# Rotary angles one down projection sooner, and eight identity products ahead of the feed-forward's first products

### Which function is being tuned?

```python
def rope_tables_2(positions):
    inv_freq = 1.0 / (ROPE_THETA_2 ** (jnp.arange(0, MLA_ROPE, 2) / MLA_ROPE))
    ang = positions.astype(jnp.float32)[..., None] * inv_freq
    return jnp.cos(ang), jnp.sin(ang)

def conv_ffn(h, up, conv_w, conv_b, down):
    u = causal_depthwise_conv(h @ up, conv_w, conv_b)
    g, val = jnp.split(u, 2, axis=-1)
    return (jax.nn.silu(g) * val) @ down

def second_block(...):
    cos, sin = rope_tables_2(positions)
    for i in range(2):
        mix = ssd_mixer(h, ...) if i == 0 else mla_attention(h, ..., *shared_kv, cos, sin)
        h = layer_norm(DN_ALPHA * h + mix, ln_mix_g[i], ln_mix_b[i])
        ff = conv_ffn(h, ffn_up[i], ffn_conv_w[i], ffn_conv_b[i], ffn_down[i])
        h = layer_norm(DN_ALPHA * h + ff, ln_ffn_g[i], ln_ffn_b[i])
        if i == 0:
            shared_kv = mla_shared_kv(h, ..., cos, sin)
```

### Which lines change?

The angles are worked out ahead of the first down projection of the same feed-forward in place of the second. As the second up projection uses the temporaries `tmp` in between, the reduced angles are kept in `positions` (the loaded position numbers, no longer needed) and in `cb[:, 0, :]`, and ACT reads them there. Besides, where the mixer is the SSD (`dense.ahead`), TensorE does eight products of the identity with a 128 by 512 tile, behind the wait for the weights and ahead of the wait for the rows, into the PSUM bank that the first product then clears.

```diff
@@ class Crossing
+        WARM = 8
@@ head_products
             if half == 0:
                 for k, _ in parts:
                     pe.wait_ge(s.lo_done, k + 1)
+                if self.dense.ahead:
+                    for _ in range(self.WARM):
+                        pe.matmul(parts[0][1], ident_r, bh[:, 0, :], start=True, stop=True)
@@ class Latents
         q_scale = oss
+        reduced = (positions[:].bitcast(F32), cb[:, 0, :])
@@ Latents.scalar
-            act.activation(self.sin, tmp[:, 2, :], ACT.Sin).then_inc(s.tab_done, 1)
+            act.activation(self.sin, self.reduced[0], ACT.Sin).then_inc(s.tab_done, 1)
             act.wait_ge(s.ang_done, 16)
-            act.activation(self.cos, tmp[:, 3, :], ACT.Sin).then_inc(s.tab_done, 1)
+            act.activation(self.cos, self.reduced[1], ACT.Sin).then_inc(s.tab_done, 1)
@@ Latents.angles
-                r = tmp[:, 2 + fn, :]
+                r = Latents.reduced[fn]
@@ the steps of a feed-forward
-                d.first_work = Latents.angles if layer == 0 and half == 1 else None
+                d.first_work = Latents.angles if layer == 0 and half == 0 else None
```

### What did one profiled run look like?

How to read it: one execution, slowest core, us unless ns; L and a number is a source line. 1 busy time by engine, 2 the same in 40 slices (tenths; PEclk the granted TensorE clock), 3 DMA queues, 4 the chain that set the end, 5 groups by cost and what they waited for, 6 DMA issues and landing times.

```text
span 2565.3 us, 31927 instructions
## 1 busy us (share of the span) xinstructions
PE 2529.1 (99%) x12846; PEld 2123.1 (83%) x12846; DVE 1342.8 (52%) x2083; ACT 1079.7 (42%) x1848; POOL 1221.0 (48%) x708
## 2 busy tenths in 40 slices
PE   8999999999999999999999999999999999999998
PEld 6788988888889888888787877988887888888887
DVE  7876550533534613517764675652663575652653
ACT  5554531333324422324654563542432654532432
POOL 3233664355445743545545445544445425544444
PEclk9999999999999999999999999999999999999999
DMA  5222333332332433334444443223323112323322
GB/s 161 63 72 60 91 99 96 95 98 83 103 95 70 119 99 95 95 92 127 137 134 124 124 154 84 76 82 115 97 83 92 39 57 74 91 83 115 98 83 74
DMA packets 440804, 245.42 MB, mean 96 GB/s; under 512 B 15536, under 2 KB 434480, under 8 KB 440656
## 3 DMA queue, kind: packets, MB, share of 16 engines
q1 hardware_dynamic: 440656, 243.37, 32.8%
HBM read 240.03 MB, written 2.26 MB: 94 GB/s over the span
## 4 chain that ended last, share of the span: by engine, by line
PE 90%; DVE 6%; ACT 2%; POOL 1%; issue 1%; DMA 0%; SPq 0%; DVEq 0%; POOLq 0%; ACTq 0%
PE ps L524 29%; PE ps L526 28%; PE ps L525 28%; PE ps L2857 1%; DVE tmp L3128 1%; ACT acc L1835 1%; PE ps L1673 1%; DVE sm L1911 0%; PE ps L1500 0%; DMA stg<-in_attn_w_qkv 0%; PE ps L1706 0%; POOL wl L498 0%; PE ps L2864 0%; PE ps L2882 0%; ACT wh L490 0%
## 5 line engine op out<-in xcount | busy, mean ns | idle before, releaser
L498 POOL TENSOR_TENSOR wl<-stg,wh 128x1024 fp32r<-128x1024 f32 (+4 forms) x445 | 999.3, 2252 | 1113.8 <-ACT wh L490 1105.0
L524 PE MATMUL ps<-hh,wh 128*128 128x512 f32 (+2 forms) x2292 | 859.4, 375 | 12.4 <-DVE hl L1352 3.5
L526 PE MATMUL ps<-hh,wl 128*128 128x512 f32 (+2 forms) x2292 | 848.7, 370 | 0.0
L525 PE MATMUL ps<-hl,wh 128*128 128x512 f32 (+2 forms) x2292 | 848.6, 370 | 0.0
L490 ACT ACTIVATE wh<-stg 128x1024 fp32r<-128x1024 f32 (+4 forms) x447 | 436.6, 985 | 321.4 <-DMA stg<-in_mlp_w_down 108.7
L524 PEld LDWEIGHTS ps<-hh,wh 128*128 128x128 f32 (+1 forms) x2292 | 432.8, 189 | 91.8 <-issue 9.8
L524 PE MATMUL ps<-bh,wh 128*128 128x512 f32 (+1 forms) x1320 | 493.2, 374 | 1.6 <-DVE acc L823 0.6
L526 PEld LDWEIGHTS ps<-hh,wl 128*128 128x128 f32 (+1 forms) x2292 | 432.6, 189 | 73.5
L525 PEld LDWEIGHTS ps<-hl,wh 128*128 128x128 f32 (+1 forms) x2292 | 433.1, 189 | 71.6 <-issue 1.2
L525 PE MATMUL ps<-bl,wh 128*128 128x512 f32 (+1 forms) x1320 | 489.1, 371 | 0.0
L526 PE MATMUL ps<-bh,wl 128*128 128x512 f32 (+1 forms) x1320 | 489.1, 371 | 0.0
(11 more groups left out here) (325 smaller groups left out, 2599.3 us busy)
## 6 DMA issues: line engine op xcount, KB each, us to landing
stg<-in_ffn_up SPq DMA_DIRECT2D x88, 512.0 KB, 3.8
stg<-in_mlp_w_up SPq DMA_DIRECT2D x64, 512.0 KB, 4.1
stg<-in_mlp_w_down SPq DMA_DIRECT2D x64, 512.0 KB, 3.9
stg<-in_ssd_in_proj SPq DMA_DIRECT2D x48, 512.0 KB, 3.9
stg<-in_attn_w_qkv SPq DMA_DIRECT2D x24, 512.0 KB, 4.0
stg<-in_conv_w_in SPq DMA_DIRECT2D x24, 512.0 KB, 3.8
stg<-in_ffn_down SPq DMA_DIRECT2D x32, 384.0 KB, 3.4
bg<-running SPq DMA_DIRECT2D x16, 640.0 KB, 5.1
```

The costliest lines, as they stand in the source:

```text
L498: pool.tensor_tensor(wl[:, slab.slot, w], stg[:, slab.slot, w], wh[:, slab.slot, w].bitcast(F32), ALU.subtract).then_inc(s.lo_done, 1)
L524: pe.matmul(po, lh, rh, start=start, stop=False)
L525: pe.matmul(po, lh, rl, start=False, stop=False)
L526: return pe.matmul(po, ll, rh, start=False, stop=stop)
```

### What were the times without the change?

| | |
|---|---|
| time, median of 3 (lowest to highest) | 2568.86 us (2566.91 to 2571.85) |
| span of the profiled execution (its time from first to last instruction) | 2565.3 us |
| PE, PEld busy | 99%, 83% of the span |
| DVE, ACT, POOL busy | 52%, 42%, 48% |
| DMA read | 94 GB/s over the span |
| mean granted TensorE clock | 0.994 of full speed |
| chain that ended last, by engine | PE 90%, DVE 6%, ACT 2%, POOL 1% |

### What was predicted before the run?

The prediction took TensorE (99% busy) to bound the kernel. From 2568.9 us, minus 7.7 for the angles and plus 0.5 for the identity products gave 2561.5 us, range 2558 to 2565.

### Did it help?

The edit hardly moved the run time (+0.15%).

The changed kernel took 2571.65 us in the median (2567.34 to 2575.42), the kernel before 2568.45 us (2563.73 to 2575.41), 21 runs of each; the ratio is 1.0015 with a 95% interval of 1.0008 to 1.0022. By the ratio it is slower by about 3.9 us (the medians lie 3.2 us apart); 7.2 us faster had been forecast (minus 7.7 plus 0.5). The profiled execution took 2571.18 us, with a span of 2569.4 us.

A forecast was written before the change was run, and what follows sets the result against it.

The forecast's parts named there:

- The step that failed: First down projection: four banks let TensorE outrun late evictions by far more than 15.6 us, so the move costs nothing.
- The gain at the old place: Second down projection: TensorE's 4.57 us wait and about 3.1 us of slow clock both go, minus 7.7 us.
- The identity products: Behind the SSD: later first real products, perhaps less slow clock; plus 0.5 us, between minus 2 and plus 3.
- The way to a slower kernel: Late crossing 2.7 us, low clock 3 us, only 4.57 us regained, crowded evictions 3 us: about 2573 us; slower 0.03.

### Why was the prediction wrong?

**The main cause.** The moved angles hold up the evictions of the first down projection, and that projection goes round only two PSUM banks. TensorE filled both, stood still for 9.24 us until the first was evicted, and then ran 4.8 us at a granted clock of 0.51, which cost about 4.8 x 0.49 = 2.4 us more. That is 11.6 of the 11.75 us by which this half of the feed-forward grew (157.74 to 169.49 us, from the crossing's last spread to the last eviction); the forecast had put this place at nothing. With the change left whole and four banks given to this projection, it took 157.73 us again, and the kernel 2557.56 us, against 2568.01 us before and 2571.65 us for the change; with three banks TensorE's wait was 3.7 us, with four there was none.

**The step that failed** was the claim that "four banks let TensorE run ahead of late evictions by far more than the block's 15.6 us". This stage has two banks, not four: the code sets the ring to `min(self.tiles, 4)`, where `self.tiles` is the output tiles in one round of the stage, which is 2 for the feed-forward's down projections. A tile takes 6.8 us here. TensorE began the first at 1721.14 and so asked for a used bank after two tiles, at about 1734.8, when the angles had 8.6 us still to run. With four banks it would have asked at about 1748.3, and the claim would have held: with four banks put in, TensorE did not wait there at all. That DVE sat idle 6.11 us ahead of the evictions was read rightly (ahead of all eight but the first), but some 43 us of room (seven times 6.11) spread over the tiles is no room for a block of 16 us in one place.

**The gain at the old place was right, mechanism and size.** Forecast were 4.57 us of waiting and 3.1 us of slow clock, 7.7 us in all; the second half of the feed-forward became 8.04 us shorter (165.23 to 157.19 us), in every run in which the angles were moved. TensorE's column sum now starts without idle time, at a clock of 1.00.

**The identity products were about right in kind, and small.** The eight products behind the SSD were counted as plus 0.5 us, between minus 2 and plus 3. From the last spread of the crossing's first half to the first real product went 2.87 us before (1600.34 to 1603.21) and 4.94 us after (1602.26 to 1607.20): 2.07 us later, within the 1.1 to 2.7 us forecast. In return they were to spare the slow stretch behind the first real product, or a part of the next one. The first stayed: 3.2 us at 0.51 before, and after the change the clock is low again from within the products to about 1608.9. The next one, in the kernel before (window of TensorE: stretch, its us, busy, granted clock, DMA share, GB/s),

```profile
1609.68:1616.30 6.62, 6.62 (x33) 0.50 0.01 2
```

is not there after the change, where the clock is 1.00 from 1608.90 to 1619.70. Across the traces this goes with where the clock stands: with the products the crossing took 36.90 and 36.86 us where they began at a clock of 1.00, and 38.52 and 38.47 us where it had fallen to 0.50 ahead of them; without them it took 38.55 and 37.35 us. With so few traces it is not shown that the products spare the stretch. Alone, they gave a ratio of 0.9993 (0.9984 to 1.0001). They do not explain the slower time, since the angles moved without them gave 1.0015 (1.0005 to 1.0024).

**The sum.** Minus 8.0 us in the second half and plus 11.75 us in the first make plus 3.7 us; the ratio of 1.0015 is plus 3.9 us. The crossing and the time ahead of it vary by up to 1.7 and 3.6 us between traces and are left out of this sum. The way to a slower kernel that the prediction named had evictions crowded behind the angles cost 3 us; it was the right place, and the wait and the slow clock behind it cost 11.75 us, about four times that.

### What carries over to other kernels?

Before a block of work is put ahead of evictions, count the buffers of that very stage: with R banks TensorE stops when the first eviction is not done R tile times after the first tile began (here two times 6.8 us against angles that ended some 22 us after it: waits of 9.2, 3.7 and 0 us with two, three and four banks), and idle time of the evicting engine between the tiles is no substitute for this. A wait taken away in one place can come back at another with the same work, so the new place is to be costed like the old: wait plus slow clock behind it. Here the move was good and lacked only banks: with four in place of two the same change was 0.9964 of the time before.

### What did the runs show of the hardware?

The same DVE instruction (`tensor_scalar`, 128 by 512) took 0.43 us where POOL was idle and about 1.7 us where a POOL instruction was under way. In the run with four banks TensorE went on, weight slabs came free, and POOL made one low part more while the angles ran; the timelines of DVE and POOL in that run:

```profile
1736.44 0.43 DVE L2313 TENSOR_SCALAR tmp<-tmp 128x512 f32<-128x512 f32 x1
...
1740.78 1.68 DVE L2318 TENSOR_SCALAR cb<-cb 128x512 f32<-128x512 f32 x1
1742.49 0.43 DVE L2319 TENSOR_SCALAR cb<-cb 128x512 f32<-128x512 f32 x1
```

```profile
1737.16 1.58 POOL L498 TENSOR_TENSOR wl<-stg,wh 128x640 fp32r<-128x640 f32 x1 [1.50 <-ACT wh L490]
1740.52 1.65 POOL L498 TENSOR_TENSOR wl<-stg,wh 128x640 fp32r<-128x640 f32 x1 [1.77 <-ACT wh L490]
```

The instruction of line 2318 began 0.26 us behind POOL's and ended 0.29 us after it; in the changed kernel with two banks POOL had ended its last one at 1740.47 us and was idle then, and the same instruction took this:

```profile
1738.94 1.53 POOL L498 TENSOR_TENSOR wl<-stg,wh 128x640 fp32r<-128x640 f32 x1 [1.58 <-ACT wh L490]
...
1742.50 0.43 DVE L2318 TENSOR_SCALAR cb<-cb 128x512 f32<-128x512 f32 x1
```

The 1.25 us between them are the whole difference between the two blocks, 17.70 us with four banks (1725.25 to 1742.95) and 16.45 us with two; with three banks the instruction took 1.64 us and the block 17.66 us, 1.21 us more. The Trainium skill, page "SBUF — State Buffer", section "Who interferes with whom", states that such an instruction of DVE can share a pair of ports with GpSimd, and that whoever comes second is blocked for the whole of the other's instruction; these rows agree, 1.68 us beside a POOL instruction of 1.65 us.

Behind idle times of 4.57 and 9.24 us TensorE's granted clock was 0.52 and 0.51 for 6.5 and 4.8 us, that is its lower level of 1.2 GHz. In the run with the identity products alone, those products themselves ran at 0.50: the clock was 1.00 from 1597.0 to 1598.5 us and 0.56 from 1598.5 to 1602.2, so it fell ahead of the products, after the crossing's column sums, 24 passes of one column each between 1594.9 and 1598.3. The sums alone do not settle it: in the changed kernel the same 24 passes were made between 1597.2 and 1600.7, and the clock stayed at 1.00 up to the products. Why it fell in the one trace and not in the other stays open. The Trainium skill, page "TensorE: Matmul & The Clock Gate", section "What's actually happening", gives two levels, 1.2 and 2.4 GHz, set by how busy the engine has been; the windows at 0.50 to 0.52 and 1.00 agree.
